# Order of the three contributions to each output tile in the S5 mixer's output products

### What is the reference?

```
bu = einsum('gpc,btgc->btgp', b_bar, u)                  # 32 groups, 64 complex states, 16 channels
_, h = associative_scan(combine, (cnt, bu), axis=1)      # h_t = lam_bar * h_{t-1} + bu_t
h = h + exp(pos * lam_dt) * h0
y = real(einsum('gcp,btgp->btgc', c, h)) + d * u         # -> gelu -> half GLU
```

### What was edited?

The three contributions to one group's tile are now issued one after another: Toeplitz, real, imaginary of g=0, and then the same of g=1. Before, the two groups took turns: both Toeplitz products, then both real ones, then both imaginary ones. Operands, shapes, banks, number of instructions, waits and the order of summation within a tile are as they were.

```diff
@@ in s5_y(j5, j)
-                out = [PS[:, 6 + g, j * NC5:(j + 1) * NC5] for g in range(2)]
                 for g in range(2):
-                    mm(out[g], TOE[:, 2 * j + g], UC[:, j5, 4 * g + j], start=True, stop=False)
-                for ri in range(2):
-                    for g in range(2):
-                        q = slice(64 * g, 64 * g + 64)
-                        last = mm(out[g], CL(j5)[q, ri, j, 1:1 + L5].rearrange("p t c -> p (t c)"), HS[q, ri, j],
+                    q, out = slice(64 * g, 64 * g + 64), PS[:, 6 + g, j * NC5:(j + 1) * NC5]
+                    mm(out, TOE[:, 2 * j + g], UC[:, j5, 4 * g + j], start=True, stop=False)
+                    for ri in range(2):
+                        last = mm(out, CL(j5)[q, ri, j, 1:1 + L5].rearrange("p t c -> p (t c)"), HS[q, ri, j],
                                   start=False, stop=(ri == 1))
                 if j == 3:
                     last.then_inc(y5_done, 1)
```

### What did one profiled run look like?

How to read it: one execution, slowest core, us unless ns; L and a number is a source line. 1 busy time by engine, 2 the same in 40 slices (tenths; PEclk the granted TensorE clock), 3 DMA queues, 4 the chain that set the end, 5 groups by cost and what they waited for, 6 DMA issues and landing times.

```text
span 1558.2 us, 34021 instructions
## 1 busy us (share of the span) xinstructions
PE 1491.2 (96%) x14104; PEld 1425.0 (91%) x14104; DVE 1078.5 (69%) x1797; ACT 474.1 (30%) x994; POOL 419.6 (27%) x251
## 2 busy tenths in 40 slices
PE   7999889998899999999999999998999999999999
PEld 6999777777799999999999998886999999999999
DVE  7998865773545885966947965664468669569487
ACT  4011355344222312313214323654133132141131
POOL 0000100000333333333433432120433333333432
PEclk9999899999799999999999999988999999999999
DMA  8552330001333344444444463222434444434433
GB/s 338 163 168 70 114 112 17 14 13 45 117 135 133 132 159 146 142 156 155 141 162 148 182 187 123 89 89 81 142 136 143 156 156 142 162 130 155 152 136 113
DMA packets 54897, 204.65 MB, mean 131 GB/s; under 512 B 22432, under 2 KB 24736, under 8 KB 36384
## 3 DMA queue, kind: packets, MB, share of 16 engines
q1 hardware_dynamic: 25776, 102.37, 18.7%
q0 software_dynamic: 12528, 82.84, 15.6%
q10 hardware_dynamic: 16480, 17.78, 3.5%
HBM read 193.26 MB, written 11.55 MB: 131 GB/s over the span
## 4 chain that ended last, share of the span: by engine, by line
PE 72%; DVE 10%; ACT 4%; issue 2%; DMA 1%; POOL 1%; DVEq 0%; POOLq 0%; ACTq 0%
PE PS L1403 9%; PE PS L1405 9%; PE PS L1404 9%; PE PS L1418 7%; PE PS L1420 7%; PE PS L1419 7%; PE PS L704 3%; PE PS L706 3%; PE PS L705 3%; ACT EEA L1911 1%; PE PS L795 1%; PE PS L788 1%; PE PS L674 1%; PE PS L675 1%; PE PS L1006 1%
## 5 line engine op out<-in xcount | busy, mean ns | idle before, releaser
L1403 PE MATMUL PS<-XH,WH 128*128 128x320 f32 x960 | 296.8, 309 | 1.5 <-POOL WL L568 1.5
L1404 PE MATMUL PS<-XL,WH 128*128 128x320 f32 x960 | 296.6, 309 | 0.0
L1405 PE MATMUL PS<-XH,WL 128*128 128x320 f32 x960 | 296.6, 309 | 0.0
L568 POOL TENSOR_TENSOR WL<-WR,WH 128x2048 fp32r<-128x2048 f32 x32 | 148.4, 4636 | 170.1 <-DMA WH<-in_w 170.1
L557 POOL TENSOR_TENSOR WL<-WR,WH 128x512 fp32r<-128x512 f32 x96 | 137.8, 1457 | 166.2 <-DMA WH<-in_w 79.2
L1403 PEld LDWEIGHTS PS<-XH,WH 128*128 128x128 f32 x960 | 180.2, 188 | 2.0 <-issue 2.0
L1404 PEld LDWEIGHTS PS<-XL,WH 128*128 128x128 f32 x960 | 180.2, 188 | 0.0
L1405 PEld LDWEIGHTS PS<-XH,WL 128*128 128x128 f32 x960 | 180.2, 188 | 0.0
L1418 PE MATMUL PS<-HB,WH 128*128 128x320 f32 x512 | 158.4, 309 | 2.2 <-DVE X L2754 1.7
L1420 PE MATMUL PS<-HB,WL 128*128 128x320 f32 x512 | 158.2, 309 | 0.0
L1419 PE MATMUL PS<-HB,WH 128*128 128x320 f32 x512 | 158.2, 309 | 0.0
(11 more groups left out here) (467 smaller groups left out, 3514.7 us busy)
## 6 DMA issues: line engine op xcount, KB each, us to landing
WR<-in_w SPq DMA_DIRECT2D x87, 1024.0 KB, 4.9
WH<-in_w POOLq DMA_DIRECT2D x55, 1024.0 KB, 5.4
WH<-in_w POOLq DMA_DIRECT2D x32, 768.0 KB, 4.7
X<-in_xT SPq DMA_DIRECT2D x16, 320.0 KB, 6.7
out<-X ACTq DMA_DIRECT2D x8, 320.0 KB, 2.2
x_spill<-X ACTq DMA_DIRECT2D x7, 320.0 KB, 2.3
X<-x_spill ACTq DMA_DIRECT2D x7, 320.0 KB, 5.4
u_rows<-UF ACTq DMA_DIRECT2D x4, 320.0 KB, 5.2
```

Of the source, the lines that this page charges most:

```text
L568: nc.gpsimd.tensor_tensor(WL[:, r], WR[:, r], WH[:, r].bitcast(F32), ALU.subtract).then_inc(w_split, 2)
L1403: mm(out, wh[:, k, wc], XH[:, k, cols], start=(k == 0), stop=False)
L1404: mm(out, wh[:, k, wc], XL[:, k, cols], start=False, stop=False)
L1405: last = mm(out, wl[:, k, wc], XH[:, k, cols], start=False, stop=(k == KT - 1))
```

### How long did it take before?

| | before |
|---|---|
| time, median of 3 | 1561.93 us (1559.89 to 1563.21) |
| profiled execution: time, span | 1559.89 us, 1558.2 us |
| TensorE matmul busy | 1491.2 us (96%) |
| VectorE busy | 1078.5 us (69%) |
| ScalarE busy | 474.1 us (30%) |
| mean granted TensorE clock | 0.977 of full speed |

### What was predicted before the run?

The prediction took full, fixed-order TensorE to bound the input projection: 3.0 us from the first two sets plus 1.2 us felt from the last two gave +4.2 us, from 1561.9 to 1566.1 us, range 1563.4 to 1568.3 us.

### Did it help?

New time over old: 1.0058, so slower.

The changed kernel takes 1569.64 us (1568.17 to 1572.64, median of 5) against 1561.48 us of the kernel before in the same comparison: a ratio of 1.0058, 95% interval 1.0034 to 1.0082, that is 5 to 13 us more. The prediction was 1566.1 us with a range up to 1568.3 us; the direction was right, the size was half of what came. Over all 29 launches of the changed kernel on record the times run from 1562.81 to 1576.73 us, with a median of 1570.35 us.

The account below looks back on a forecast made before the run.

Parts of the forecast that it names:

- TensorE is full in this stage and its order is fixed, so its delays carry on.: Input projection, about 95 to 178 us: nearly every TensorE delay pushes later work; first two sets shift VectorE's chain 3.0 us.
- A call costs 0.37 us more, because eight half-height records no longer have neighbours on the other half, each then taking a full step.: Each projection call: eight half-height records take 0.98 us at 0.123 us each; 5.9 us more TensorE time over 16 calls.
- It is being neighbours that makes them overlap.: Half-height products in a call: 0.076 us a record was read as overlap between neighbours on different row halves.
- Part of the last two sets' cost falls into slack at the end of the stage.: Stage end, key norms: of 2.9 us, 1.0 to 1.8 us is felt; the rest falls into TensorE's idle 3.25 us.
- That the products are cheap in themselves and nothing is lost: Rival: half-height records at 80 columns are cheap without taking turns, so time stays at 1561.9 us; chance of same 0.25.

### Why the direction was right and the size half of it

The main cause, as measured: in the changed order the Toeplitz product of the second group, which reads all 128 rows, stands between the 64-row products of the two groups. That costs a call of `s5_y`, which makes two groups in 12 records, 0.75 us (1.10 to 1.85 us), in two parts.

- **The two groups no longer run side by side: 0.44 us.** With both groups moved onto one row half, everything else as before, a call took 1.54 us. So TensorE works on the two row halves at the same time. That it is a product over all rows that keeps them apart is shown by two runs: with both Toeplitz products issued first a call took 1.10 us again, and with each Toeplitz product cut to the 64 rows of its group, in the changed order, 1.21 us.
- **Two more changes between 128-row and 64-row products: 0.31 us.** With one Toeplitz product moved between the real and the imaginary parts, and the pairs kept, a call took 1.42 us, so a change costs 0.155 us. The Trainium skill, "TensorEngine Tiling (Array Packing)", Key Properties, says that a change of tiling mode drains the engine. A price of 0.155 us a change fits that; the rows don't show what happens within it.
- The two add up, 1.10 + 0.44 + 0.31 = 1.85 us, and neither depends on the other:

| us a call | two changes of height | four changes of height |
|---|---|---|
| the halves overlap | 1.10 (kernel before) | 1.42 (one Toeplitz product moved) |
| no overlap | 1.54 (both groups on one half) | 1.85 (changed kernel) |

Point by point:

- *TensorE is full in this stage and its order is fixed, so its delays carry on.* Right. The GELU step of VectorE behind the first two sets moved by 6 us against the first call, all of eight calls' 8 x 0.75 us.
- *A call costs 0.37 us more, because eight half-height records no longer have neighbours on the other half, each then taking a full step.* This is the step that failed. The observation behind it was sound (eight such records in 0.61 us, too fast for one after another), but it held one cost where there were two, and priced that one 0.07 us low. It took 0.123 us a record from four Toeplitz records together with the change of height behind them, and let eight of them replace 0.61 us, which holds the far side of that change and the one back to the projection. With no overlap but otherwise the old order, the eight took 1.04 us, not the 0.98 us reckoned. The 0.318 us a record read at 320 columns holds such edges too: inside that run the starts are 0.27 us apart. The change between heights, whose price stood inside those same starts, was never named as something that the new order has more of: two more a call, 0.31 us, or 5 us in 16 calls, stood in the sum at nothing.
- *It is being neighbours that makes them overlap.* Wrong. With all of one group's 64-row products issued ahead of the other's, but both Toeplitz products first, a call still took 1.10 us and the kernel as long as before (ratio 0.9996, 0.9977 to 1.0015). What matters is whether a product over all rows stands between, not whether the halves take turns. That the overlap was lost in the changed order all the same, as predicted, was luck: it was lost to the Toeplitz product in the middle, which the prediction did not weigh. The Trainium skill, "TensorE: Matmul & The Clock Gate", The mechanism, says that weight loads run ahead where the row group differs. The trace agrees: with Toeplitz products over 64 rows a weight load of the second group's Toeplitz product started at 128.47 us, ahead of one of the first group's real part at 128.51 us that was issued before it. The same section also has matmuls starting strictly in program order. There the trace differs: in that run the second group's first record started at 128.47 us, ahead of three records of the first that were issued before it, of which the next started at 128.58 us. The measurement decides.
- *Part of the last two sets' cost falls into slack at the end of the stage.* Right, in kind and size: a slack of 1.1 to 1.9 us was read, and 1.9 us were absorbed (idle ahead of the next stage 3.25 to 1.32 us). With the right price of a call the same sum gives 16 x 0.75 - 1.9 = 10.1 us. A wait of TensorE for ScalarE in the middle of the stage, not in the sum, took up another 0.4 us, which leaves 9.7 us. The stretch from the first call to TensorE's wait behind the projection grew by 9.6 us, the time by 9.1 us by the ratio (5 to 13 us by its interval).
- *That the products are cheap in themselves and nothing is lost* was given a chance of one in four. The run with both groups on one half rules it out: same height, same count, 0.44 us a call more.

### What carries over to other kernels?

Here products on different row halves of TensorE overlapped whenever nothing over all rows stood between them, whether they took turns or not. So group products by height first. When an order is changed, count in the old and in the new order both the runs of equal height and their borders: here a border cost 0.155 us, more than the 0.11 us step from one 80-column float32 record to the next on the same half (128.47 to 128.58 us). And take a price per record from starts well inside a run, not from a run with its edges.

### What was not expected of the hardware?

The two row halves behaved much like two queues. In the variant of the changed order in which all products have 64 rows, the second half's first record started at 128.47 us together with one of the first half's, although four of the first half's, this one among them, were issued ahead of it. The call took 1.21 us for 12 records, with the change of height at its entry. The second half began there 0.29 us after the first half, which began at 128.18 us and had six records issued ahead of it. Why the second half did not begin at once isn't shown, nor how far ahead its work can be found. With four records of one half issued ahead of four of the other, behind two products over all rows, the eight took 0.61 us, as when they took turns.
